# Meta tokens placed behind the tokens, with high and low operand rows at a pitch of 1280 bytes

## What was changed

The meta rows move behind the tokens: high rows of a tile of `hn` are elements 0 to 271 (256 tokens, then 16 meta), low rows begin at element 320, and a tile takes 640 elements. `lo2` is gone, and all stages read the low rows from `hn`. `xc_parts` has its high and low rows 320 elements apart too, and starts at element 0 of `act`. In PSUM the meta columns stand behind the tokens, so VectorE takes a finished half out with two instructions, one for the meta columns and one for the scaled tokens, into the same layout as before. To make room, several small tensors are joined or put into `work`, and the 128 x 128 matrix of ones becomes one column, read with a stride of zero.

```diff
-MAIN = 64
+LOW = 320
...
-        sb("gap_a", [P, 48])
-        hn = sb("hn", [P, NT, MAIN + 2 * T], F32R)
+        small = sb("small", [P, 48])
+        hn = sb("hn", [P, NT, 2 * LOW], F32R)
...
-        meta_lo = hn[:, :, MAIN - 2 * META:MAIN - META]
+        meta_hi, meta_lo = hn[:, :, T:TM], hn[:, :, LOW + T:LOW + TM]
...
-            lo2 = sb("lo2", [P, NT, TM], F32R, early)
...
-        xc_parts = [view(act_flat, 16 + j * GW * 2 * TM, GW, 2 * TM) for j in range(2)]
+        xc_parts = [view(act_flat, j * GW * 2 * LOW, GW, 2 * LOW) for j in range(2)]
...
-        row_a, row_b, row_c = [rows3[:, j, :] for j in range(3)]
+        row_a, row_b, row_c = [work[0:HEADS, j * T:(j + 1) * T] for j in range(3)]
...
-                    last = mm(psum[:, 6, src * T:(src + 1) * T], ones[:, 0:P], (part, part2)[src], start=True, stop=True)
+                    last = mm(psum[:, 6, src * T:(src + 1) * T], ones[:, 0:1].to_broadcast([P, P]), (part, part2)[src],
+                              start=True, stop=True)
...
-                            mm(o, hi[:, kk, w], hn[:, kt, MAIN - META:MAIN + T], start=(kt == 0), stop=False)
-                            mm(o, hi[:, kk, w], lo2[:, kt, :], start=False, stop=False)
-                            last = mm(o, lo[:, kk, w], hn[:, kt, MAIN - META:MAIN + T], start=False, stop=(kt == NT - 1))
+                            mm(o, hi[:, kk, w], hn[:, kt, 0:TM], start=(kt == 0), stop=False)
+                            mm(o, hi[:, kk, w], hn[:, kt, LOW:LOW + TM], start=False, stop=False)
+                            last = mm(o, lo[:, kk, w], hn[:, kt, 0:TM], start=False, stop=(kt == NT - 1))
...
-            run("pool_in", None, waits=[(sem("lo2_made"), 1 + q + 1) for q in range(4)], middle=lambda: norm_total(2, 2),
+            run("pool_in", None, waits=operand_waits(2), middle=lambda: norm_total(2, 2),
...
-                            mm(o, hi[:, m // 2, k, w], xq[:, kt, TM:2 * TM], start=False, stop=False)
+                            mm(o, hi[:, m // 2, k, w], xq[:, kt, LOW:LOW + TM], start=False, stop=False)
...
-                    elif j in (4, 5) and double:
-                        low_operand(n, g, gain, j == 5)
+                    elif j == 4 and double:
+                        low_operand(n, g, gain)
...
-            V.tensor_copy(lo2[:, :, 0:META], meta_lo.bitcast(F32)).then_inc(sem("lo2_made"), 1)
...
-                        V.tensor_tensor(dst(2 * i + s), psum[:, 4 * s:4 * s + 4, 0:TM], over_tiles(scale[:, :]), ALU.mult)\
+                        to, total = dst(2 * i + s), psum[:, 4 * s:4 * s + 4, :]
+                        V.tensor_copy(to[:, :, 0:META], total[:, :, T:TM])
+                        V.tensor_tensor(to[:, :, META:TM], total[:, :, 0:T], over_tiles(stream_scale), ALU.mult)\
                             .then_inc(psum_freed, 1)
```

More of the change, by code:

```diff
@@ L118, in build @@
         h = sb("h", [P, NT, T])
-        sb("gap_a", [P, 48])
-        hn = sb("hn", [P, NT, MAIN + 2 * T], F32R)
+        small = sb("small", [P, 48])
+        gain2, sp8 = small[:, 0:NT], small[:, NT:2 * NT]
+        onecol = small[:, 2 * NT:3 * NT].rearrange("p (a b) -> p a b", b=HEADS)
+        hn = sb("hn", [P, NT, 2 * LOW], F32R)
         with ExitStack() as early:
@@ L124, in build @@
         act = sb("act", [P, NT, 2 * T], F32R)
-        meta_lo = hn[:, :, MAIN - 2 * META:MAIN - META]
+        meta_hi, meta_lo = hn[:, :, T:TM], hn[:, :, LOW + T:LOW + TM]
         cols = sb("cols", [P, len(STAGES) * P])
         ident = sb("ident", [P, P])
[L128 to L138, removed]
-            lo2 = sb("lo2", [P, NT, TM], F32R, early)
+        consts = sb("consts", [P, 8])
+        ones, eps, tiny, rms_out = consts[:, 0:1], consts[:, 1:2], consts[:, 2:3], consts[:, 3:5]
+        gate_b = consts[0:2 * HEADS, 5:6]
+        scale = sb("scale", [P, T])
+        work = sb("work", [P, 8704])
         misc = sb("misc", [P, NT * TM])
@@ L165, in build @@
         squares2, part2 = view(work, 0, GW, T), work[:, 1024:1024 + T]
-        r1, r2 = work[:, 8208:8208 + T], work[:, 8464:8464 + T]
-        stream_scale = scale[:, META:TM]
+        r1, r2 = work[:, 7440:7440 + T], work[:, 7696:7696 + T]
+        stream_scale = scale[:, :]
         def over_tiles(row, n=GW):
@@ L193, in build @@
         pool_v = view(work, 0, NT, TM)
-        xc = view(work, 4400, NT, TM)
+        xc = view(work, 4352, NT, TM)
         out_nat = view(work, 0, 2, D)
         act_flat = act[:, :, :].rearrange("p a b -> p (a b)")
-        xc_parts = [view(act_flat, 16 + j * GW * 2 * TM, GW, 2 * TM) for j in range(2)]
-        lru_pad = [view(heads_flat, at, GW, TM + 3) for at in (0, 2192)]
+        xc_parts = [view(act_flat, j * GW * 2 * LOW, GW, 2 * LOW) for j in range(2)]
+        lru_pad = [view(heads_flat, at, GW, TM + 3) for at in (0, 2560)]
         pool_sums = [view(heads_flat, 1100, GW, TM), xc[:, 12:16, :]]
-        gy, gs = view(heads_flat, 4368, GW, T), view(heads_flat, 5392, GW, T)
+        gy, gs = view(heads_flat, 5120, GW, T), view(heads_flat, 6144, GW, T)
         pool_row = (12, 8, 12, 12)
@@ L203, in build @@
         X_BANK = (2, 6, 4, 2)
-        rows3 = sb("rows3", [HEADS, 3, T])
-        row_a, row_b, row_c = [rows3[:, j, :] for j in range(3)]
+        row_a, row_b, row_c = [work[0:HEADS, j * T:(j + 1) * T] for j in range(3)]
         logits = misc[0:2 * HEADS, 4096:4352]
@@ L211, in build @@
         ccol = sb("ccol", [P, 2, HEADS])
-        gate_b = sb("gate_b", [2 * HEADS, 1])
         z_q, i_q, a_q, w_q = [view(misc, j * GW * TM, GW, TM) for j in range(4)]
@@ L218, in build @@
         mask = work[:, 8336:8336 + T]
-        onecol = sb("onecol", [P, HEADS, HEADS])
         half_loaded = [sem(f"half_loaded_{r}") for r in range(SLOTS)]
@@ L489, in _ @@
             pool.memset(tiny[:, :], 1e-30).then_inc(sem("ones_ready"), 1)
-            pool.memset(scale[:, 0:META], 1.0).then_inc(sem("ones_ready"), 1)
             pool.wait_ge(sem("const_cleared"), 3)
@@ L631, in from_hn @@
             def from_hn(kt):
-                return hn[:, kt, MAIN:MAIN + 2 * T].rearrange("p (a t) -> p a t", t=T)
+                return hn[:, kt, :].rearrange("p (a t) -> p a t", t=LOW)[:, :, 0:T]
             def operand_waits(n):
@@ L923, in first_high @@
                 for m in range(GW):
-                    last = A(hn[:, GW * q + m, MAIN:MAIN + T], turned(q, m), ACT.Copy, scale=col("norm_mix_g", GW * q + m))
+                    last = A(hn[:, GW * q + m, 0:T], turned(q, m), ACT.Copy, scale=col("norm_mix_g", GW * q + m))
                 last.then_inc(sem("operand_hi"), 1)
@@ L929, in high @@
                 for m in range(GW):
-                    last = A(hn[:, ds(GW * g + m, 1), MAIN:MAIN + T], h[:, ds(GW * g + m, 1), :], ACT.Copy,
+                    last = A(hn[:, ds(GW * g + m, 1), 0:T], h[:, ds(GW * g + m, 1), :], ACT.Copy,
                              scale=gain(GW * g + m))
@@ L957, in meta_root @@
                 ac.wait_ge(sem("meta_loaded"), 16)
-                ac.wait_ge(sem("ones_ready"), 4)
+                ac.wait_ge(sem("ones_ready"), 3)
                 A(meta_sq, meta_nat, ACT.Square, accum_out=meta_ss[:, 0:1]).then_inc(sem("meta_squared"), 1)
@@ L1381, in sum_squares, with low_operand @@
                     V.tensor_tensor(dst, dst, src[:, 0, :], ALU.add).then_inc(sem("squares_summed"), 1)
-            def low_operand(n, g, gain, wide=False):
+            def low_operand(n, g, gain):
                 ve.wait_ge(sem("operand_hi"), 4 * n + g + 1)
@@ L1387, in low_operand @@
                     t = GW * g + m
[L1388 to L1392, removed]
+                    last = V.scalar_tensor_tensor(hn[:, ds(t, 1), LOW:LOW + T], h[:, ds(t, 1), :], gain(t),
+                                                  hn[:, ds(t, 1), 0:T].bitcast(F32), ALU.mult, ALU.subtract)
+                last.then_inc(sem("operand_split"), 1)
             def scale_from_root(count):
@@ L1406, in first_low @@
                     f = GW * q + m
-                    last = V.scalar_tensor_tensor(hn[:, f, MAIN + T:MAIN + 2 * T], turned(q, m), col("norm_mix_g", f),
-                                                  hn[:, f, MAIN:MAIN + T].bitcast(F32), ALU.mult, ALU.subtract)
+                    last = V.scalar_tensor_tensor(hn[:, f, LOW:LOW + T], turned(q, m), col("norm_mix_g", f),
+                                                  hn[:, f, 0:T].bitcast(F32), ALU.mult, ALU.subtract)
                 last.then_inc(sem("operand_split"), 1)
@@ L1475, in copy_rest @@
                                      cols[:, g1:g1 + NT].unsqueeze(2).to_broadcast([P, NT, META]), ALU.mult))
-                link(V.tensor_copy(hn[:, :, MAIN - META:MAIN], meta_f))
-                link(V.tensor_tensor(meta_lo, meta_f, hn[:, :, MAIN - META:MAIN].bitcast(F32), ALU.subtract))
+                link(V.tensor_copy(meta_hi, meta_f))
+                link(V.tensor_tensor(meta_lo, meta_f, meta_hi.bitcast(F32), ALU.subtract))
             def softplus():
@@ L1788, in xc_low @@
```

(2 more changed lines are left out.)

## The program it belongs to

```python
def second_block(x, meta_tokens, norm1_g, w_in, pool_w, pool_scale, conv_w, conv_b, ...):
    meta = jnp.broadcast_to(meta_tokens[None].astype(x.dtype), (B, N_META, x.shape[-1]))
    h = jnp.concatenate([meta, x], axis=1)                    # 16 + 256 positions
    ...
        u = rmsnorm_2(h, norm1_g[l])
        proj = u @ w_in[l]
        v_pool, v_lru, v_gelu, g_pool, g_lru = jnp.split(proj, IN_SPLITS, axis=-1)
        pool_out = pool_mixer(v_pool, pool_w[l], pool_scale[l])          # causal window means
        xc = causal_depthwise_conv(v_lru, conv_w[l], conv_b[l])
        lru_out = rg_lru(xc, gate_a_w[l], gate_a_b[l], ...) * jax.nn.gelu(v_gelu)
        merged = jax.nn.sigmoid(g_pool) * pool_out + jax.nn.sigmoid(g_lru) * lru_out
        h = h + merged @ w_out[l]
        u2 = rmsnorm_2(h, norm2_g[l])
        h = h + jnp.square(jax.nn.relu(u2 @ mlp_w1[l])) @ mlp_w2[l]
    out = rmsnorm_2(h, final_g)
    return out[:, N_META:]
```

## Where the time went without the edit

| what | value |
|---|---|
| device time, median of 3 | 2673.36 us (2673.04 to 2675.34) |
| the profiled execution: its own time, and its span | 2673.49 us, 2671.6 us |
| granted TensorE clock, mean | 0.999 of full |
| busy: TensorE / VectorE / ScalarE | 2649.7 / 1669.6 / 1280.0 us |
| chain that ended last: matmuls of L566, L567, L568 | 29% each |
| chain that ended last: matmuls of L593, L594, L595 | 2% each |
| pool_in and lru_in, 1367.1 to 1562.6 us (195.5 us): TensorE / VectorE busy | 194.66 / 136.78 us |
| low rows of the last stage's tokens, per tile of 128 x 256 on VectorE (L1389) | 478 to 482 ns |

### Its profile

One profiled execution on the slowest core, in us unless ns is written; L12 is line 12 of the kernel. 1 busy time (PEld: TensorE's weight loads), 2 busy tenths in 40 slices (PEclk: granted clock), 3 DMA queues, 4 the chain that ended last, 5 costly groups with the idle time before them and its releaser, 6 DMA issues.

```text
span 2671.6 us, 54421 instructions
## 1 busy us (share of the span) xinstructions
PE 2649.7 (99%) x23003; PEld 2636.2 (99%) x23003; DVE 1669.6 (62%) x1757; ACT 1280.0 (48%) x1460; POOL 1.8 (0%) x14
## 2 busy tenths in 40 slices
PE   8999999999999999999999999999999999999998
PEld 7999999999999999999999999999999999999998
DVE  5664655566776576567684787676666555564554
ACT  5444454445554454455553466664454344443443
POOL 0000000000000000000000000000000000000000
PEclk9999999999999999999999999999999999999999
DMA  6556666666666666666666666666666666666663
GB/s 198 158 166 192 194 194 192 195 192 196 190 195 190 197 193 191 196 190 195 190 182 174 174 182 190 191 191 195 192 193 193 196 192 196 192 195 192 195 193 131
DMA packets 265386, 503.49 MB, mean 188 GB/s; under 512 B 17702, under 2 KB 26590, under 8 KB 265182
## 3 DMA queue, kind: packets, MB, share of 16 engines
q1 hardware_dynamic: 262916, 500.53, 63.6%
q10 hardware_dynamic: 2282, 0.26, 0.1%
HBM read 498.63 MB, written 2.10 MB: 187 GB/s over the span
## 4 chain that ended last, share of the span: by engine, by line
PE 96%; DVE 2%; ACT 1%; issue 0%; DMA 0%; DVEq 0%; ACTq 0%
PE psum L567 29%; PE psum L568 29%; PE psum L566 29%; PE psum L593 2%; PE psum L594 2%; PE psum L595 2%; DVE wlo L1348 1%; PE psum L816 0%; PE psum L818 0%; PE psum L817 0%; PE psum L651 0%; ACT whi L898 0%; DVE work L1715 0%; ACT hn L924 0%; DVE hn L1407 0%
## 5 line engine op out<-in xcount | busy, mean ns | idle before, releaser
L1348 DVE TENSOR_TENSOR wlo<-raw,whi 128x1024 fp32r<-128x1024 f32 (+1 forms) x952 | 1148.3, 1216 | 738.1 <-ACT whi L898 736.9
L898 ACT ACTIVATE whi<-raw 128x1024 fp32r<-128x1024 f32 (+1 forms) x952 | 990.6, 1052 | 1038.0 <-DMA raw<-in_mlp_w 347.8
L566 PE MATMUL psum<-hn,whi 128*128 128x256 f32 x4431 | 1227.1, 277 | 4.7 <-DVE wlo L1348 4.6
L567 PE MATMUL psum<-hn,whi 128*128 128x256 f32 x4448 | 1230.7, 277 | 0.0
L568 PE MATMUL psum<-hn,wlo 128*128 128x256 f32 x4448 | 1229.7, 276 | 0.0
L566 PEld LDWEIGHTS psum<-hn,whi 128*128 128x128 f32 x4431 | 832.9, 188 | 7.1 <-issue 6.5
L567 PEld LDWEIGHTS psum<-hn,whi 128*128 128x128 f32 x4448 | 836.5, 188 | 0.1
L568 PEld LDWEIGHTS psum<-hn,wlo 128*128 128x128 f32 x4448 | 836.2, 188 | 0.0
L567 PE MATMUL psum<-act,whi 128*128 128x256 f32 x2544 | 703.1, 276 | 0.0
L568 PE MATMUL psum<-act,wlo 128*128 128x256 f32 x2544 | 702.2, 276 | 0.0
L566 PE MATMUL psum<-act,whi 128*128 128x256 f32 x2529 | 698.3, 276 | 1.3 <-DVE act L1371 1.3
(11 more groups left out here) (244 smaller groups left out, 981.2 us busy)
## 6 DMA issues: line engine op xcount, KB each, us to landing
raw<-in_w_in SPq DMA_DIRECT2D x320, 512.0 KB, 3.7
raw<-in_mlp_w SPq DMA_DIRECT2D x256, 512.0 KB, 3.7
raw<-in_w_up SPq DMA_DIRECT2D x160, 512.0 KB, 3.6
raw<-in_w_down SPq DMA_DIRECT2D x84, 512.0 KB, 3.7
raw<-in_w_out SPq DMA_DIRECT2D x64, 512.0 KB, 4.1
raw<-in_w_branch_m SPq DMA_DIRECT2D x16, 512.0 KB, 3.7
raw<-in_w_branch_c SPq DMA_DIRECT2D x16, 512.0 KB, 3.7
raw<-in_w_up SPq DMA_DIRECT2D x16, 384.0 KB, 3.3
```

Source lines behind the costliest of these rows:

```text
L566: mm(o, hi[:, kk, w], both[:, 0, :], start=first and m % 2 == 0, stop=False)
L567: mm(o, hi[:, kk, w], both[:, 1, :], start=False, stop=False)
L898: A(filled(whi[:, n % SLOTS, :], ph, i, loc), filled(raw[:, n % SLOTS, :], ph, i, loc), ACT.Copy)\
L1348: V.tensor_tensor(filled(wlo[:, n % SLOTS, :], ph, i, loc), filled(raw[:, n % SLOTS, :], ph, i, loc), filled(whi[:, n % SLOTS, :].bitcast( ...
```

## On the chip

New time over old: 0.9983, so close to no change.

The changed kernel takes 2668.27 us (median of 15; 2666.98 to 2670.27) against 2673.01 us before (median of 15; 2672.23 to 2675.42), measured side by side. The ratio is 0.9983, 95% interval 0.9976 to 0.9989: 4.7 us or 0.17% less. So the direction held, the size was more than twice too large, and the outcome is the one that had a chance of 0.11 (a change within 0.2%).

What follows compares the result with a forecast made beforehand. The prediction took TensorE, through the pace at which matmuls follow each other, to bound the kernel. Its sum was 2673.4 - 10.2 (pool_in, lru_in) - 1.1 (gates) - 0.5 (wait) = 2661.6 us, range 2657 to 2667 us.

Steps and rivals of the forecast that it cites:

- TensorE's pace bounds the kernel: Whole kernel: TensorE busy 99% of the span; in pool_in and lru_in 194.7 of 195.5 us, VectorE 136.8 us.
- 16 more columns cost more than their 6.7 ns because of the operand's place: pool_in: 272 columns at 126.7 ns against 113 ns for 256, so 13.3 ns more, read partly as place.
- A 272-column matmul at a good place takes 120 ns: Gates, pool_in, lru_in: 120 ns where the operand starts at a multiple of 256 bytes from act's start, 126.7 ns elsewhere.
- The old pace is 126.7 ns throughout: Claimed gain of 6.7 ns each: 10.2 us over 1536 matmuls of pool_in and lru_in, 1.1 us over 160 in gates.
- The wait at pool_in's start shrinks: pool_in's 0.8 us wait for VectorE's second low copy should shrink, as that copy is gone; 0.5 us in the sum.
- The 256-column matmuls keep their place and pace: The 256-column matmuls, 87% of the chain, were claimed to stay unchanged, with no term in the sum.
- The strongest way to the other side: Rival: 126.7 ns belong to 272 columns, TensorE wins nothing, about 2674 us; within 0.2% had 0.11, slower 0.03.
- the forecast's own sum: Whole kernel: 2673.4 - 10.2 (wide stages) - 1.1 (gates) - 0.5 (wait) = 2661.6 us.

## Afterwards

### Why the gain was less than half of the forecast

The main cause of the measured gain is the pace of the 1728 matmuls of 272 columns. In pool_in and lru_in, the two stages of 272 columns, it went from 126.0 ns in the mean to 123.3 ns, 4.1 us over 1536 of them, and in the gates from 125.6 to 123.3 ns, 0.4 us over 192. What moves the pace is the place of the moving operand (its byte address modulo 256) relative to the place of the weights. With the changed kernel's operands moved down by 64 bytes and the weights left, the two stages took 195.2 us instead of 190.4 us and the kernel 2782.2 us; with operands and weights both moved up by 128 bytes it stayed at 2667.8 us. And the old pace comes back outside the kernel: its low operands lay at places 32, 96, 160 and 224 from tile to tile, high ones at 0, and its tiles went at 125.7, 126.7, 126.7 and 125.4 ns. Sequences of matmuls alone with these places took 125.5, 126.6, 126.7 and 125.2 ns.

- **TensorE's pace bounds the kernel, and the change acts in pool_in, lru_in and the gates.** Right. The two stages became 5.0 us shorter in the traces (195.4 to 190.4 us), and nothing behind them took it back. TensorE waited in them for none of VectorE's copies out of PSUM, which now take two instructions.
- **16 more columns cost more than their 6.7 ns because of the operand's place.** Half right. Of the 6.6 ns beyond them 3.3 went at the best place, 123.3 ns, and 3.3 stayed. And the forecast had the operand's own place, with 126.7 ns for every place but one. It is the distance to the weights: operands at place 64 take 123.4 ns with the weights at 128 and 126.7 ns with the weights at 0, and operands at 192 the reverse. With the weights at 128 four of eight places lie between, at 125.2 to 125.7 ns, and two are at 123.4 ns.
- **A 272-column matmul at a good place takes 120 ns.** This is the step that failed. It takes 123.3 ns: in the changed kernel, in the one moved up by 128 bytes, and in sequences of matmuls alone at the best of eight places; 120 ns were found nowhere. The forecast had it from the gates, whose six matmuls took 0.753 us where six at 126.7 ns take 0.760, and gave the whole 7 ns to the one operand at the start of a 256-byte step. That was one of several ways to split a sum over six. Another fits it too: the four places of the gates' operands take 125.2, 126.7, 126.7 and 123.4 ns by themselves, and weighted two high to one low that is 125.65 ns. But this is not shown either. In the trace of before the triples of even tiles go at 126.8 ns and those of odd tiles at 124.2, where this split has 125.7 and 125.6. The two mixtures run alone took 125.9 and 126.3 ns. Why the old gates went at 125.6 ns, faster than both, stays open. That 120 ns is not the pace of a good place is shown.
- **The old pace is 126.7 ns throughout.** Also too much. That was read over fifteen matmuls in two tiles; over the four places that the low rows took by turns it is 126.0 ns. So each matmul gained 2.7 ns, not 6.7: 4.1 us in the place of 10.2, and 0.4 us in the place of 1.1 for the gates.
- **The wait at pool_in's start shrinks.** Right: 0.8 us before and none after, where 0.5 us had been taken. It stood 19 us into pool_in, at the last quarter of the low rows. A wait of 0.2 us for VectorE at the sum of squares inside pool_in is new.
- **The 256-column matmuls keep their place and pace.** Right: from 1160 to 1260 us one matmul of each triple appears 295 times before and after, 113.3 ns to a matmul. But it was the term with the most at stake, and the forecast gave it no price: a place 64 bytes lower costs 109 us there.
- **The strongest way to the other side, that 126.7 ns belong to the columns.** Half right: of the 13.3 ns between 256 and 272 columns 10 are left at the best place found, and 3.3 went with the place.

With 123.3 and 126.0 ns the forecast's own sum would be 2673.0 - 4.1 - 0.4 - 0.8 = 2667.7 us. Measured are 2668.27 us. In the profiled run 1.8 us were given back early, at 75.6 to 79 us, where the granted clock fell to 1.2 GHz (thirteen matmuls at 213 ns). Whether the change makes that more frequent is open: six of its 15 runs lie at 2669.7 us and above, the other nine at 2668.3 us and below, and ten runs of the same kernel moved up by 128 bytes all lie between 2667.0 and 2668.7 us.

What the diff's description says, all operands at one place, is not what pays. All three operands at place 0 are at one place and take 126.7 ns.

The Trainium skill's page "SBUF — State Buffer", in its section "Who interferes with whom", gives TensorE two independent read ports, one for the moving operand and one for the weight load, and says that TensorE never waits on anyone. By that rule the distance between the two operands should not matter; here it moves a matmul by up to 3.3 ns at 272 columns and 6.5 ns at 256 (113.3 to 119.8). The measurements decide, though they do not tell what inside the chip the two reads share.

### What to carry to other kernels

Where TensorE streams back to back, place the moving operands against the weights' place modulo 256 bytes, and measure the few places with a short sequence of the kernel's own matmuls: here 64 bytes were worth 114 us of 2668, and any tensor added ahead of the operands can lose them. Measure the mixtures that the kernel has, too: with only the low rows of `hn`, one operand of three, 128 bytes off the good place, the kernel took 2729.8 us, 62 us more. Don't take the pace of one operand from a sum over several at different places; a sum has many splits, and a lone sequence has one. A pace read from a short stretch has to cover a full turn of whatever changes from tile to tile.

### What the hardware showed beyond that

The pace at 256 columns has a memory. The same 256-column sequence, weights at 128 and operands at 64, took 113.3 ns at the start of one run of lone matmuls and 117.8 ns later in it, behind sequences at other places; in the other such run it took 117.8 ns at the start and 113.3 ns later. The changed kernel has this too: behind the last 272-column matmul of lru_in the 256-column ones go at (1561.97 - 1559.61) / 20 = 118 ns, and only behind a matmul that is split in two (L557, L558) do they go at 113 ns, (1563.92 - 1562.90) / 9. The timeline of after:

```profile
1559.61 0.28 PE L560 MATMUL psum<-act,whi 128*128 128x256 f32 x1
...
1561.97 0.28 PE L562 MATMUL psum<-act,wlo 128*128 128x256 f32 x1
...
1562.44 0.22 PE L557 MATMUL psum<-act,whi 128*128 128x128 f32 x1
1562.50 0.27 PE L558 MATMUL psum<-act,whi 128*128 128x128 f32 x1
...
1562.90 0.28 PE L560 MATMUL psum<-act,whi 128*128 128x256 f32 x1
...
1563.92 0.28 PE L560 MATMUL psum<-act,whi 128*128 128x256 f32 x1
```

In this kernel it costs about 25 x 4.5 ns = 0.1 us a time. Which earlier matmuls bring the one pace and which the other stays open: in the run of lone matmuls that went back to 113.3 ns no split matmul came before, only sequences of 272 columns. At 272 columns no such second pace was seen. With weights at 128 and operands at 64 alone, the pace against the columns was 112 ns at 240, 120 at 260 and 264, 123.4 at 272, 128.9 at 280, 133.3 at 288 and 146.7 at 320: it does not grow evenly with the columns.
